# Column tiles of a decoder layer: all further projections inside the mixers' steps, through HBM

### What does this kernel compute?

```python
def _layer(x, prm, lb, rel_bias, conv_buf, ssm0, hgrn0, kv_bufs):
    n, L, D = x.shape
    u = x @ prm['w_in']
    (z, xbc, dt_raw, bq, bf, bi, bg, cq, ck, cv, gates) = jnp.split(u, np.cumsum(IN_WIDTHS)[:-1].tolist(), axis=-1)
    ya, conv_new, ssm_new = _mamba2(z, xbc, dt_raw, conv_buf, ssm0, prm['conv_w'], prm['conv_b'], prm['dt_bias'],
                                    prm['a_log'], prm['d_skip'], prm['ssm_norm_g'])
    yb, hgrn_new = _hgrn2(bq, bf, bi, bg, hgrn0, lb, prm['hgrn_norm_g'])
    yc, kv_new = _dilated_mixer(cq, ck, cv, rel_bias, kv_bufs)
    ga, gb, gc = jnp.split(jax.nn.sigmoid(gates), 3, axis=-1)
    merged = ga * (ya @ prm['w_branch_a']) + gb * (yb @ prm['w_branch_b']) + gc * (yc @ prm['w_branch_c'])
    x = _layernorm(DEEPNORM_ALPHA * x + merged @ prm['w_out'], prm['ln1_g'], prm['ln1_b'])
    f = _moe(x.reshape(n * L, D), prm['router_w'], prm['router_b'], prm['moe_w1'], prm['moe_b1'],
             prm['moe_w2'], prm['moe_b2']).reshape(n, L, D)
    x = _layernorm(DEEPNORM_ALPHA * x + f, prm['ln2_g'], prm['ln2_b'])
    return x, (conv_new, ssm_new, hgrn_new, kv_new[0], kv_new[1], kv_new[2])
```

### Which lines change?

The `Projector` gets 74 tiles instead of 32: mixer c's 18 tiles are projected inside mixer b's steps, and the 24 gate tiles inside the rest of mixer b and mixer c. The stage "pc" is gone. Results go to HBM; mixer c loads q, k and v from there and uses PSUM banks 0 to 5 alone (one bank for its transposes and one for its products where there were two of each), and the two classes of strided order are applied in ScalarE's copy. The stores of the projected tiles are now issued by ScalarE's queue. The merge has only the branch products left, loads each gate tile from HBM, works four jobs ahead in PSUM and keeps its result in SBUF; it also loads the weights of the output projection. Mixer b starts once 16 tiles are stored and loads f in two pieces.

```diff
     def on_sync(self, sp, n):
-        for e in range(self.at["sp"], self.at["sp"] + n):
-            kind, i, h = self.entries[e]
-            if kind == "half" and h == 0:
-                continue
-            if kind == "half" and i + 2 < self.count:
+        for kind, i, h in self.entries[self.at["sp"]:self.at["sp"] + n]:
+            if kind == "half" and h == 1 and i + 2 < self.count:
                 sp.wait_ge(self.s_lo, i + 1)
                 self.load(sp, i + 2)
-            sp.wait_ge(self.s_ev, e + 1)
-            if kind == "half":
-                sp.dma_start(self.columns[i], self.m.p_out[:, i % 3]).then_inc(self.s_out[i % 3], 16)
-            else:
-                r = self.turned.index(i)
-                sp.dma_start(self.rows.rearrange("(c q) d -> q c d", c=NC)[:, :, r * 128:(r + 1) * 128], self.m.p_rows[:, r % 2])\
-                    .then_inc(self.s_rows[r % 2], 16)
         self.at["sp"] += n
...
@@ -399,14 +377,27 @@
                 a, b = self.part(h)
                 if h == 0 and i >= 3:
                     act.wait_ge(self.s_out[i % 3], 16 * (i // 3))
-                act.copy(m.p_out[:, i % 3, a:b], out[:, 0:b - a]).then_inc(self.s_ev, 1)
-                if h == 1 and i + 2 < self.count:
-                    self.high(act, i + 2)
+                if i in self.classes:
+                    r = self.classes[i]
+                    if h == 1:
+                        act.copy(m.p_out[:, i % 3, TP:T], out[:, 256:264])
+                    act.copy(m.p_out[:, i % 3, 0:TP].rearrange("p (r i) -> p i r", r=r)[:, a // r:(a + 256) // r, :],
+                             out[:, 0:256].rearrange("p (i r) -> p i r", r=r)).then_inc(self.s_ev, 1)
+                else:
+                    act.copy(m.p_out[:, i % 3, a:b], out[:, 0:b - a]).then_inc(self.s_ev, 1)
+                if h == 1:
+                    if i + 2 < self.count:
+                        self.high(act, i + 2)
+                    act.wait_ge(self.s_ev, e + 1)
+                    act.dma_start(self.columns[i], m.p_out[:, i % 3]).then_inc(self.s_out[i % 3], 16)
             else:
                 r = self.turned.index(i)
                 if r >= 2:
                     act.wait_ge(self.s_rows[r % 2], 16 * (r // 2))
                 act.copy(m.p_rows[:, r % 2], out.rearrange("p (c q) -> p c q", c=NC)).then_inc(self.s_ev, 1)
+                act.wait_ge(self.s_ev, e + 1)
+                act.dma_start(self.rows.rearrange("(c q) d -> q c d", c=NC)[:, :, r * 128:(r + 1) * 128], m.p_rows[:, r % 2])\
+                    .then_inc(self.s_rows[r % 2], 16)
         self.at["act"] += n
...
         @block.sync
         def _(sp):
-            pj.stored(sp, 4 * BH)
             cols = pj.columns
...
+            pj.stored(sp, 2 * BH)
+            for i in range(2):
+                sp.dma_start(f.rearrange("p (h q) -> p h q", h=BH)[:, 4 * i:4 * i + 4], cols[BH + 4 * i:BH + 4 * i + 4, :, 0:TP].rearrange("h p q -> p h q"))\
+                    .then_inc(s_f[i], 16)
             sp.dma_start(lbr, t["hgrn_lb"][0].rearrange("(h p) -> h p", p=128)).then_inc(s_ld, 16)
             sp.dma_start(reset, t["c_reset"][0].partition_broadcast(128)).then_inc(s_ld, 16)
             sp.dma_start(q.rearrange("p (h q) -> p h q", h=BH), cols[0:BH, :, 0:TP].rearrange("h p q -> p h q")).then_inc(s_q, 16)
...
+            pj.on_sync(sp, 6)
             sp.wait_ge(s_g, 1)
...
             pe.wait_ge(s_ld, 48)
             pe.transpose(m.bank[:, 5, 0:8], lbr, m.ident[0:8, 0:8]).then_inc(s_lt, 1)
+            pj.on_tensor(pe, 14)
...
                     last = pe.matmul(pair(j)[:, i // 4, (i % 4) * 128:(i % 4 + 1) * 128], k[:, c0:c0 + 128], q[:, c0:c0 + 128],
                                      start=True, stop=True)
                 last.then_inc(s_at, 1)
+            pj.on_tensor(pe, 4)
...
                                          qW[:, c0:c0 + 128], start=True, stop=True)
                     last.then_inc(s_at, 1)
-
+                if n % 4 < 3:
+                    pj.on_tensor(pe, 1)
+
...
-            act.activation(kW, kW, ACT.Silu).then_inc(s_g, 1)
             act.wait_ge(s_F, 1)
             link(act.activation(f, f, ACT.Sqrt))
             act.activation(f, f, ACT.Ln).then_inc(s_ln, 1)
+            pj.on_scalar(act, 4)
+            act.wait_ge(s_gin, 16)
+            act.activation(kW, kW, ACT.Silu).then_inc(s_g, 1)
+            pj.on_scalar(act, 6)
             for n in range(len(steps)):
...
@@ -1357,6 +1394,8 @@
                         pe.wait_ge(s_t, n - 4)
                     pe.matmul(m.bank[:, n % 5, :], m.ident[0:TS, bb:bb + 1].broadcast_to([TS, 128]), vs[:, hg * 512:(hg + 1) * 512],
                               start=True, stop=True).then_inc(s_vb, 1)
+                if 2 <= bb < 9:
+                    pj.on_tensor(pe, 1)
                 if bb >= 3:
                     pe.wait_ge(s_up, 2 * (bb - 3) + 2)
                     for h in range(BH):
...
+        cols, rows = pj.columns, pj.rows
...
+        pj.stored(sp, 4 * BH + 18)
+        sp.dma_start(kn, cols[KC + 2:KC + 6, :, 0:TP].rearrange("i p q -> p i q")).then_inc(s_kc, 16)
+        sp.dma_start(newc[:], cols[4 * BH:4 * BH + 18, :, TP:T].rearrange("i p q -> p i q"), allow_slow_non_contiguous=True).then_inc(s_smp, 16)
+        sp.dma_start(kT[:, 0:2], cols[KC:KC + 2, :, 0:TP].rearrange("i p q -> p i q")).then_inc(s_kd, 16)
+        sp.dma_start(qT[:], cols[4 * BH:KC, :, 0:TP].rearrange("i p q -> p i q")).then_inc(s_q, 16)
...
+        pj.on_tensor(pe, 2)
+        pe.wait_ge(s_fe, 1)
+        pe.wait_ge(s_q, 16)
+        pe.wait_ge(s_kd, 16)
...
+
+        scores(0)
+        for u, (g, n) in enumerate(todo):
+            if u + 1 < nu:
+                scores(u + 1)
+            pj.on_tensor(pe, 1)
+            nb = width[u] // 128
+            pe.wait_ge(s_exp, u + 1)
+            for r in range(nb):
+                if rounds[u] + r >= 1:
+                    pe.wait_ge(s_pe_, rounds[u] + r)
+                for i in range(4):
+                    b = 4 * r + i
+                    last = pe.transpose(m.bank[:, 4, i * 128:(i + 1) * 128], P[u % 2][:, b * 128:(b + 1) * 128], m.ident[:])
                 last.then_inc(s_tr, 1)
-                pe.wait_ge(s_pe_, u + 1)
-                if u >= 2:
-                    pe.wait_ge(s_nm, u - 1)
-                if u == NC:
-                    pe.wait_ge(s_vl, 16 * 5)
-                for h in range(4):
-                    for b in range(nb):
-                        vv = (vt[:, n - nb + 1 + b, :], v1[:, n, :], v2[:, n, :])[g]
-                        last = pe.matmul(m.bank[:, 6 + u % 2, h * 64:(h + 1) * 64], pT[u % 2][:, h * nb + b, :],
-                                         vv[:, h * 64:(h + 1) * 64], start=(b == 0), stop=(b == nb - 1))
-                last.then_inc(s_pv, 1)
-            pe.wait_ge(s_yc, 1)
+            pj.on_tensor(pe, 1)
...
+
+        shifted(0)
+        for u, (g, n) in enumerate(todo):
+            if u + 1 < nu:
+                shifted(u + 1)
+            pj.on_vector(dve, 2)
...
+        start = [("w", 0), ("a", 0), ("a", 1), ("w", 1), ("c", 0), ("c", 1)]
 
...
         @block.sync
         def _(sp):
-            for i, br in enumerate("acb"):
+            def loads(n):
+                br, ct = jobs[n]
+                sp.dma_start(m.mw_raw[:, n % 4, 0:kts[br], :],
+                             t["w_branch_" + br][0, :, ct * 128:(ct + 1) * 128].rearrange("(k p) n -> p k n", p=128)).then_inc(s_w[n % 4], 16)
+                sp.dma_start(m.sg[:, n % 4, :], pj.columns[4 * BH + 18 + gate_at[br] * KT + ct]).then_inc(s_g[n % 4], 16)
+            loads(0)
...
+            for n in range(1, 4):
+                loads(n)
+            for i, br in ((1, "c"), (2, "b")):
                 sp.dma_start(ysrc[br][:, :, 0:TP], y_d["abc".index(br)][:, 0:kts[br]]).then_inc(s_y[i], 16)
...
-                sp.dma_start(mg_d[:, ct], m.yaT[:, ct, :]).then_inc(s_wo, 16)
-            sp.wait_ge(s_wo, 16 * KT)
+            for i in range(2):
+                sp.dma_start(m.wo_raw[:, i], t["w_out"][0, :, i * 512:(i + 1) * 512].rearrange("(k p) n -> p k n", p=128)).then_inc(s_wo, 16)
+            for n in range(4, len(jobs)):
+                sp.wait_ge(s_lo, order[("w", n - 4)])
+                sp.wait_ge(s_prod, 2 * (n - 4) + 2)
+                loads(n)
+            sp.wait_ge(s_wo, 32)
...
         def _(pe):
             for n, (br, ct) in enumerate(jobs):
+                hi, lo = yparts[br]
+                nk = kts[br]
                 for h in range(2):
                     cols = slice(h * HALF, (h + 1) * HALF)
-                    if n >= 2:
-                        pe.wait_ge(s_prod, 2 * (n - 2) + h + 1)
-                    for g in range(2):
-                        pe.wait_ge(s_lo, max(order[("w", n, g)], order[(br, 0, h)] if g else 0))
-                        hi, lo = yparts[br] if g else (m.x_hi, m.x_lo)
-                        nk = kts[br] if g else KT
-                        for k in range(nk):
```

(137 more changed lines are left out.)

628 lines of the change are left out of this document (318 added, 310 removed).

### What does the profiler show before the change?

How to read it: one execution, slowest core, us unless ns; L and a number is a source line. 1 busy time by engine, 2 the same in 40 slices (tenths; PEclk the granted TensorE clock), 3 DMA queues, 4 the chain that set the end, 5 groups by cost and what they waited for, 6 DMA issues and landing times. The chain is left out here.

```text
span 2920.1 us, 35519 instructions
## 1 busy us (share of the span) xinstructions
PE 2363.1 (81%) x13505; PEld 2048.4 (70%) x13505; DVE 1831.3 (63%) x1741; ACT 1324.5 (45%) x1208; POOL 331.9 (11%) x224
## 2 busy tenths in 40 slices
PE   7988887255779763599974599999999999999962
PEld 6988777255569552599953477778777777777750
DVE  2126553488622355324335488889888888888857
ACT  2124453242412150223120477777777777777740
POOL 0000101042000000100023101111111111111114
PEclk8979998678769755699985699999999999999985
DMA  3213225501431203524142599999999999999953
GB/s 105 72 36 98 66 88 172 184 29 43 145 94 59 64 8 116 166 69 120 44 152 106 199 350 370 374 367 376 370 372 372 367 369 370 372 362 373 374 223 141
DMA packets 260024, 593.99 MB, mean 203 GB/s; under 512 B 22212, under 2 KB 162928, under 8 KB 226076
## 3 DMA queue, kind: packets, MB, share of 16 engines
q1 hardware_dynamic: 247820, 558.38, 53.0%
q0 software_dynamic: 12112, 34.30, 3.0%
HBM read 538.45 MB, written 54.44 MB: 203 GB/s over the span
## 5 line engine op out<-in xcount | busy, mean ns | idle before, releaser
L2450 DVE TENSOR_TENSOR ew_lo<-ew_raw,ew_hi 128x2048 fp32r<-128x2048 f32 x384 | 875.0, 2289 | 146.5 <-ACT ew_hi L2499 145.4
L2499 ACT CAST ew_hi<-ew_raw 128x2048 fp32r<-128x2048 f32 x384 | 732.9, 1916 | 292.3 <-PE bank L2402 224.2
L2402 PE MATMUL bank<-ew_hi,ex_hi 128*128 128x512 f32 x1024 | 279.6, 395 | 0.4 <-DVE ex_lo L2455 0.4
L2402 PE MATMUL bank<-ew_hi,ex_lo 128*128 128x512 f32 x1024 | 275.6, 391 | 0.0
L2402 PE MATMUL bank<-ew_lo,ex_hi 128*128 128x512 f32 x1024 | 274.7, 390 | 0.0
L2402 PEld LDWEIGHTS bank<-ew_hi,ex_hi 128*128 128x128 f32 x1024 | 190.7, 189 | 50.7 <-issue 6.5
L2402 PEld LDWEIGHTS bank<-ew_hi,ex_lo 128*128 128x128 f32 x1024 | 193.4, 189 | 40.7
L2402 PEld LDWEIGHTS bank<-ew_lo,ex_hi 128*128 128x128 f32 x1024 | 193.2, 189 | 40.3
L384 PE MATMUL bank<-x_hi,p_hi 128*128 128x264 f32 (+1 forms) x512 | 157.9, 308 | 42.8 <-DVE p_lo L352 22.1
L2411 PE MATMUL bank<-ew_hi,act_hi 128*128 128x512 f32 x512 | 162.0, 398 | 2.6 <-DVE act_lo L2469 2.6
L2411 PE MATMUL bank<-ew_hi,act_lo 128*128 128x512 f32 x512 | 159.0, 392 | 0.0
(11 more groups left out here) (500 smaller groups left out, 4939.0 us busy)
## 6 DMA issues: line engine op xcount, KB each, us to landing
ew_raw<-in_moe_w SPq DMA_DIRECT2D x384, 1024.0 KB, 7.1
p_raw<-in_w_in SPq DMA_DIRECT2D x32, 512.0 KB
merge_arena<-in_w_in SPq DMA_DIRECT2D x24, 512.0 KB, 4.1
pa_w_raw<-in_w_in SPq DMA_DIRECT2D x10, 1024.0 KB
pc_w_raw<-in_w_in SPq DMA_DIRECT2D x9, 1024.0 KB
columns<-p_out SPq DMA_DIRECT2D x32, 260.0 KB, 2.2
combine_arena<-choice_out SPq DMA_DIRECT2D x4, 2048.0 KB, 13.5
c_arena<-in_cache_kv_w SPq DMA_DIRECT2D x3, 2048.0 KB, 12.3
```

The costliest lines, as they stand in the source:

```text
L2402: last = pe.matmul(m.bank[:, n, :], x[:, k, :], w[:, p % RING, n * 512:(n + 1) * 512], start=False, stop=(k == KT - 1 and w is m.w_lo))
L2450: dve.tensor_tensor(m.w_lo[:, p % RING, :], m.raw[:, p % RAW, :], m.w_hi[:, p % RING, :].bitcast(F32), ALU.subtract).then_inc(s_lo, 1)
L2499: act.copy(m.w_hi[:, p % RING, :], m.raw[:, p % RAW, :]).then_inc(s_hi, 1)
```

### How fast was the old version?

| what | before |
|---|---|
| time, median of 3 runs | 2937.74 us (2929.18 to 2941.13) |
| profiled execution: its own time | 2921.78 us |
| profiled execution: span | 2920.1 us |
| busy: PE | 2363.1 us, 81% |
| busy: DVE | 1831.3 us, 63% |
| busy: ACT | 1324.5 us, 45% |
| granted TensorE clock, mean of the span | 0.867 |

### What happened to the run time?

New time over old: 0.9606, so faster.

| what | before | after |
|---|---|---|
| time, median | 2933.99 us (4 runs) | 2819.53 us (4 runs, 2808.66 to 2825.22) |
| ratio to before, 95% interval | | 0.9606 [0.9584, 0.9627] |
| profiled execution: its own time, span | 2921.78, 2920.1 us | 2808.66, 2807.0 us |
| granted TensorE clock, mean | 0.867 | 0.888 |

A forecast was written before the change was run, and what follows sets the result against it. The prediction took TensorE to bound the projection stage and merge, and VectorE's chains and loads to end last in the two mixers. Removing 291 us and adding 30 us nets 261 us: 2678 us forecast, range 2630 to 2740 us.

The forecast's parts named there:

- What the change removes, 291 us: Time taken out of three stages: projection stage 146 us, merge 130 us, output projection 15 us; sum 291 us.
- TensorE's time for the tiles, 244 to 264 us: Second and third mixer: 42 added tiles of 48 matmuls, 244 us at 0.121 us each, up to 264 us.
- A higher granted clock that shortens the mixers' own matmuls by 60 to 80 us: Second and third mixer: a denser TensorE gets a higher clock, shortening their own matmuls by some 60 to 80 us.
- Idle TensorE time in the two mixers is 223 us, so the work fits: Second and third mixer: 223 us of idle TensorE time, with shorter own matmuls, holds the added tiles, though not without friction.
- 30 us of lengthening for both mixers: Second and third mixer: fixed tile order, half tiles holding up chains, 42 splits and ScalarE's copies cost 30 us together.
- the net of 261 us: Whole kernel: 291 us removed less 30 us of lengthening gives a gain of 261 us.

### Why was the prediction wrong?

The main cause of the outcome: the 42 column tiles that moved into the steps of the second and third mixer made the mixers 175.7 us longer (499.8 to 675.5 us), where 30 us were counted. The three other stages gave 283.0 us, as counted; the 107.3 us between are nearly all of the gain (113.1 us between the two profiled spans, 114.5 us between the medians, where 256 us were forecast).

The lengthening has two large parts of about the same size: the tiles' matmuls in TensorE's fixed order, and the tiles' loads and splits. With only one matmul of each half tile and no loads and splits the mixers took 540.8 us. From there, all the matmuls alone added 59.4 us, loads and splits alone 56.9 us, and both together 134.7 us. What loads and splits cost beside the matmuls is for the most part not work: with casts and subtractions of the same shape that wait for nothing the mixers took 611.6 us, with the real loads and splits in their place 675.5 us. These 63.9 us are waits along the tiles' chain of load, cast, subtraction and matmul, through engines that work in fixed order, with the loads' traffic.

- What the change removes, 291 us: right. The projection stage gave 141.2 us (146 were counted, from a window a little wider than the stage), the merge 129.7 us (130 counted), the output projection 12.1 us (15 counted).
- TensorE's time for the tiles, 244 to 264 us: low. The tiles' 2016 matmuls kept it busy for 288.8 us in the changed kernel's mixers, 143 ns each where 121 to 131 were taken.
- A higher granted clock that shortens the mixers' own matmuls by 60 to 80 us: right. Their busy time fell by 77 us, from 277.3 us to 489.4 - 288.8 = 200.6 us (by 85 us without the tiles' transposes, 8.3 us of the 200.6), with a granted clock of 0.79 and 0.83 in the two mixers where it had been 0.69 and 0.52. With 23 of 24 of the tiles' matmuls left out it was 0.68 and 0.51, in the third mixer near the lower level of 1.2 GHz again. This is what the Trainium skill says in "TensorE: Matmul & The Clock Gate", section "What's actually happening": the share of clock pulses let through follows how busy the array has been recently. The trace agrees: 0.52 in the third mixer became 0.83 with the tiles inside.
- "Idle TensorE time in the two mixers is 223 us, so the work fits": wrong as a step. Net of the shorter own matmuls, 489.4 - 277.3 = 212 us of busy time went in, and idle time fell only from 222.5 to 186.1 us. Idle time was not free time: at mixer b's start TensorE, VectorE and ScalarE waited for small loads, and TensorE still waits 31.5 us there (with three tiles moved ahead of that wait the kernel took 2806.04 us, 13.5 less, which is not clear of the noise); in the steps it waits for VectorE, and the tiles' entries stand in orders that must be kept.
- "30 us of lengthening for both mixers": the term that failed, 175.7 us in its place. The forecast named the right items, half tiles that hold up a chain, 42 splits, ScalarE's copies, and gave them far too little. Built up from the kernel before, the runs showed: rebuilt stages and stores 14.6 us; copies, transposes and one matmul of each half 26.4 us; the matmuls 59.4 us, a fifth of the 288.8 us in which the tiles' lines hold TensorE, so most of them did hide; the splits as pure work 11.4 us; the splits' and loads' waits and traffic 63.9 us. The sizes depend on the order in which they are added: put in last, the matmuls cost 77.8 us (597.7 to 675.5), and loads and splits together 75.3 us. So no one of the two is shown to be the larger. The 14.6 us, from single executions, are not clear of the noise.
- What the forecast did not see is how the tiles' chain hangs on the fixed orders. VectorE meets a subtraction at a fixed place in its own order and stands still until the cast is done: 131.4 us in 17 waits. The cast of tile i + 2 is placed behind the copy of tile i in ScalarE's order, because there are two weight buffers, and that copy waits for TensorE; this was the last thing waited for in 68.0 us of the waits. In 47.3 us it was the tile's load, and in 16.0 us ScalarE was busy with the mixers' own work. In the second mixer ten entries of the tiles, with five subtractions, stand before the scan; the scan's input was ready at 606.4 us and the scan began at 633.3 us, and the longest wait between, 14.75 us, ended on a load that SyncE had issued 12 us after its buffer came free, because it stood before a store of the mixer's own.
- ScalarE's waits for TensorE were longer, 262.4 us, but 220.3 us of them remained in the run that kept the splits' work and dropped their waits, and that run's mixers were 63.9 us shorter. This points to VectorE's waits as the ones on the path: ScalarE's cost little where nobody waits for a cast behind them.
- A slip: 2937.74 us, the median before that the forecast went from, less the net of 261 us is 2677 us, not the 2678 that were forecast. It changes nothing.

Left open: how the 63.9 us part between the waits, the loads' places in SyncE's order and their traffic. That VectorE's 131.4 us part as said is read from one trace; with the matmuls gone ScalarE waited 89.4 us for loads, so the load is a real link. A third weight buffer, loads issued by another queue, or other places of the entries were not tried.

### What carries over to other kernels?

Before work is put into another stage's idle time, ask of each gap which engines are idle in it and what ends it: a gap in which everybody waits for a load takes nothing unless the new entries stand ahead of that wait, and a gap on TensorE is of full use only if the engine on the path (here, by the traces, VectorE) is not made to wait for the new work's own chain. Follow that chain through every engine's order, the one that issues the loads included: a tile's load that stands behind a mixer's store waits for what the store waits for. Count the links of the inserted work, not only its busy time: here the splits cost 11.4 us as work alone and 75.3 us with their waits and loads. A test for this is cheap: do the same-shaped work on stale data without its waits and compare.

### What did the runs show of the hardware?

- TensorE's granted clock in the third mixer was 0.52 before, 0.83 with the tiles inside and 0.51 with the tiles reduced to one matmul a half. The busy time of the two mixers' own matmuls fell by 77 us with the tiles inside.
- The same subtraction of 128 x 1024 took 1259 ns on average as a real split and 1338 ns (with a plain f32 output) when it ran without waits, both next to other engines' work. In the changed kernel the casts took 1043 to 1081 ns each and the median subtraction 1224 ns (the longest 2967 ns), so what the splits cost was not slow instructions.
